# Decoder trunk: storing x later, and scaling its rows before the norm's factors are copied

**Profiler page.** The page is one execution under the profiler, slowest core; times in us unless marked ns, Lnnn a source line. Parts: engine busy times, 40 slices in busy tenths (PEclk is TensorE's granted clock), DMA queues, the critical chain, the costliest instruction groups (busy, mean ns, idle before and its releaser), DMA issues.

```text
span 1778.5 us, 29801 instructions
## 1 busy us (share of the span) xinstructions
PE 1750.6 (98%) x12362; PEld 1712.4 (96%) x12362; DVE 829.1 (47%) x909; ACT 496.6 (28%) x901; POOL 919.2 (52%) x492
## 2 busy tenths in 40 slices
PE   7999999999999999999999999999999999999998
PEld 6999999999999999999989998999999999999997
DVE  4733216353535254445837587444454444632213
ACT  6533101111111144556102135333333333201003
POOL 3697433333232332323437449988888886344550
PEclk9999999999999999999999999999999999999999
DMA  7242311212122424364733441223222222723112
GB/s 244 101 139 96 119 48 51 71 50 71 50 83 75 169 63 153 114 218 139 205 100 120 142 143 48 72 83 97 80 73 93 71 71 83 280 74 123 58 59 96
DMA packets 166947, 187.89 MB, mean 106 GB/s; under 512 B 7225, under 2 KB 143665, under 8 KB 166873
## 3 DMA queue, kind: packets, MB, share of 16 engines
q1 hardware_dynamic: 139008, 144.27, 25.2%
q10 hardware_dynamic: 27865, 42.56, 7.0%
HBM read 133.05 MB, written 53.76 MB: 105 GB/s over the span
## 4 chain that ended last, share of the span: by engine, by line
PE 48%; DVE 3%; ACT 1%; POOL 1%; issue 0%; DMA 0%; DVEq 0%; ACTq 0%; SPq 0%
PE pair_ps L1053 24%; PE unit_ps L992 19%; PE unit_ps L1424 4%; POOL slots_b L876 0%; DVE s_lo L2088 0%; DVE a_lo L2088 0%; DVE wide L2560 0%; DVE temp L2558 0%; DVE q_b L2382 0%; POOL mixed L867 0%; PE task_banks L1310 0%; DMA a_lo<-h_spill 0%; PE unit_ps L1433 0%; PE task_banks L1311 0%; DMA out_y_prompt<-y_row 0%
## 5 line engine op out<-in xcount | busy, mean ns | idle before, releaser
L992 PE MATMUL unit_ps<-a_hi,w_part 128*128 128x344 f32 x2976 | 601.5, 327 | 3.6 <-DVE a_lo L2074 3.3
L860 POOL TENSOR_TENSOR w_part<-w_raw,consts 128x1024 fp32r<-128x1024 f32 (+1 forms) x77 | 184.7, 2398 | 643.6 <-PE unit_ps L992 621.0
L992 PEld LDWEIGHTS unit_ps<-a_hi,w_part 128*128 128x128 f32 x2976 | 485.3, 189 | 12.9 <-issue 9.7
L992 PE MATMUL unit_ps<-a_lo,w_part 128*128 128x344 f32 x1488 | 315.9, 320 | 0.0
L992 PEld LDWEIGHTS unit_ps<-a_lo,w_part 128*128 128x128 f32 x1488 | 251.4, 189 | 0.0
L1053 PE MATMUL pair_ps<-a_hi,slots_a 128*128 128x258 f32 x1344 | 226.6, 283 | 3.4 <-DVE a_lo L2088 1.6
L863 POOL TENSOR_TENSOR w_part<-w_raw,w_part 128x1024 fp32r<-128x1024 f32 (+1 forms) x79 | 207.8, 2630 | 15.6 <-DVE a_lo L2074 9.7
L1053 PEld LDWEIGHTS pair_ps<-a_hi,slots_a 128*128 128x128 f32 x1344 | 189.3, 190 | 4.5 <-DVE a_lo L2088 1.8
L992 PE MATMUL unit_ps<-b_hi,w_part 128*128 128x344 f32 x720 | 133.4, 320 | 0.0
L1053 PE MATMUL pair_ps<-a_lo,slots_b 128*128 128x258 f32 x672 | 122.4, 284 | 1.4 <-issue 1.3
L2097 DVE TENSOR_TENSOR h_out<-pair_ps,snap 128x516 f32<-128x516 f32 x56 | 38.9, 694 | 172.8 <-ACT snap L1525 112.5
(11 more groups left out here) (283 smaller groups left out, 2892.6 us busy)
## 6 DMA issues: line engine op xcount, KB each, us to landing
w_raw<-in_w_in SPq DMA_DIRECT2D x46, 512.0 KB, 3.8
h_spill<-h_out SPq DMA_DIRECT2D x11, 1032.0 KB, 4.9
raw_a<-in_w_gate_up SPq DMA_DIRECT2D x11, 1024.0 KB, 6.9
raw_b<-in_w_gate_up SPq DMA_DIRECT2D x11, 1024.0 KB, 5.1
gate_spill<-stage ACTq DMA_DIRECT2D x16, 516.0 KB, 2.8
a_lo<-h_spill SPq DMA_DIRECT2D x15, 516.0 KB, 5.3
w_raw<-in_w_down SPq DMA_DIRECT2D x16, 448.0 KB, 3.5
att_in<-att_spill ACTq DMA_DIRECT2D x3, 2048.0 KB, 9.0
```

Of the source, the lines that this page charges most:

```text
L860: pool.tensor_tensor(part[:, 0], raw, one, ALU.mult).then_inc(w_high, 1)
L992: mm = pe.matmul(unit_ps[s][:, n, 0:PIECE], w_part[:, slot, w, k0 + by * k, :], x[:, k, n * PIECE:(n + 1) * PIECE], start=(k == 0 and part ...
```

**Timings so far.**

| what | value |
|---|---|
| time, median of 3 runs | 1780.31 us (1780.12 to 1780.61) |
| profiled execution: its time, its span | 1780.31 us, 1778.5 us |
| TensorE matmul busy | 1750.6 us, 98% |
| VectorE, ScalarE, GpSimd busy | 829.1, 496.6, 919.2 us |
| mean granted clock of TensorE | 0.997 |
| TensorE busy, 20 to 35 us | 11.80 of 15 us |
| TensorE busy, 35 to 80 us | 45.00 of 45 us |
| TensorE busy, 80 to 1700 us | 1612.71 of 1620 us |

**Task.**

```python
def _rms_norm(x, g):
    x32 = x.astype(jnp.float32)
    y = x32 * lax.rsqrt(jnp.mean(x32 * x32, axis=-1, keepdims=True) + RMS_EPS)
    return (y * g.astype(jnp.float32)).astype(x.dtype)

def _token_mix(hn, w_in, w_ret_branch, w_att_branch, w_out, ret_s0, kv_bufs):
    ...
    proj = hn @ w_in
    rq, rk, rv, rg, aq, ak, av, gr, ga = jnp.split(proj, np.cumsum(COL_SIZES)[:-1].tolist(), axis=-1)
    ...
    merged = jax.nn.sigmoid(gr) * r_branch + jax.nn.sigmoid(ga) * a_branch
    return merged @ w_out, ret_s1, new_kv

def _trunk(...):
    for l in range(DEPTH):
        ...
        hn = _rms_norm(x, norm_mix[l])
        y, s1, kv = _token_mix(hn, ...)
        x = x + y
        hn = _rms_norm(x, norm_ffn[l])
        gate, up = jnp.split(hn @ w_gate_up[l], 2, axis=-1)
        x = x + (jax.nn.silu(gate) * up) @ w_down[l]
    y = _rms_norm(x, norm_final)
```

**Change tried.** Three things are reordered. SyncE issues all four early weight loads ahead of the store of x, where the last two came behind it; each load still waits for the split that frees its buffer. ScalarE does its wait for the store and the scaling of the lower four rows ahead of the copies of the norm's factors, where it was behind them. VectorE makes the first of its two sets of sums ahead of the take of unit 0 and of the wait for the factors. No operation is added or taken away. `load` is the helper that holds a load back: `wait(sp, w_split, pl.n(j) - 1)`, then the transfer to buffer `j % 2`; `U_EARLY` is 0, so `Place(0)` and `Place(U_EARLY)` are the same.

```diff
--- before.py
+++ after.py
@@ -603,13 +603,12 @@
                     sp.dma_start(x_row[0:SAMPLES, r, :], a["x_sample"][:, 0, :]).then_inc(x_loaded[r], 16)
                 if t == X_ROWS:
                     load(Place(0), 0, KT, w_in[:, :, cols[0]:cols[0] + P])
-            load(Place(U_EARLY), 1, KT, w_in[:, :, cols[1]:cols[1] + P])
+            for j in range(1, 4):
+                load(Place(0), j, KT, w_in[:, :, cols[j]:cols[j] + P])
 
             for b in range(2):
                 sp.wait_ge(task_free[b], CHUNKS + 1)
             sp.dma_start(x_spill.rearrange("k p t -> p k t"), wide[:]).then_inc(x_spilled, 16)
-            for j in range(2, 4):
-                load(Place(U_EARLY), j, KT, w_in[:, :, cols[j]:cols[j] + P])
 
             def in_load(x, raw, t):
 
@@ -1500,6 +1499,10 @@
             for n, c in ((P, slice(0, CHUNKS)), (SAMPLES, slice(CHUNKS, CHUNKS + 1))):
                 act.activation(x_factor[0:n, c], x_factor[0:n, c], ACT.Sqrt, scale=1.0 / D,
                                bias=const("eps", n)[:, 0:1]).then_inc(x_root, 1)
+            act.wait_ge(x_spilled, 16)
+            for k in range(KH):
+                act.wait_ge(a_ready, k + 1)
+                act.activation(wide[:, k, :], wide[:, k, :], ACT.Copy, scale=gains[:, 0, k:k + 1]).then_inc(in_scaled, 1)
             for j, tiles in enumerate(X_NORM):
                 n = min(len(tiles) * P, TOKENS - tiles[0] * P)
                 c = tiles[0] * P
@@ -1545,10 +1548,6 @@
                 act.activation(out, raw, ACT.Copy).then_inc(in_high, 1)
 
 
-            act.wait_ge(x_spilled, 16)
-            for k in range(KH):
-                act.wait_ge(a_ready, k + 1)
-                act.activation(wide[:, k, :], wide[:, k, :], ACT.Copy, scale=gains[:, 0, k:k + 1]).then_inc(in_scaled, 1)
             early_gate(0)
             two = (slice(0, 2), slice(2, 4))
             upper = (slice(KH, KH + 2), slice(KH + 2, KT))
@@ -2109,10 +2108,11 @@
             step.settle()
             two = (slice(0, 2), slice(2, 4))
             upper = (slice(KH, KH + 2), slice(KH + 2, KT))
-            for b in range(2):
-                dve.wait_ge(task_free[b], T_RET // 2)
-            staged(Place(U_EARLY), 0, 0)
             for i in range(2):
+                if i == 1:
+                    for b in range(2):
+                        dve.wait_ge(task_free[b], T_RET // 2)
+                    staged(Place(U_EARLY), 0, 0)
                 dve.wait_ge(in_scaled, 2 * i + 2)
                 a11, a12 = wide[:, two[i], first], wide[:, upper[i], first]
                 a21, a22 = wide[:, two[i], second], wide[:, upper[i], second]
```

**Forecast.** The prediction took TensorE to bound the stretch from 35 to 80 us; 10.5 us of waiting plus 3.1 us of half clock made 13.6 us, giving 1793.9 us, range 1789.5 to 1797.0 us.

**Effect.** New time over old: 1.0074, so slower.

| | before | changed |
|---|---|---|
| time, median | 1780.21 us (6 runs) | 1792.99 us (6 runs, 1792.27 to 1794.38) |
| profiled execution: its time, its span | 1780.31 us, 1778.5 us | 1793.64 us, 1791.8 us |
| TensorE busy, 35 to 50 us | 15.00 of 15 us | 7.62 of 15 us |
| granted clock of TensorE, 50 to 60 us | 1.00 | 0.55 |
| mean granted clock | 0.997 | 0.993 |

The changed kernel is slower: ratio 1.0074, 95% interval 1.0060 to 1.0086, or 12.8 us.

What follows compares the result with a forecast made beforehand.

Steps and rivals of the forecast that it cites:

- TensorE bounds the stretch, so VectorE's earlier sums shorten nothing: From 35 to 80 us TensorE is busy for all 45 us, so VectorE's earlier sums shorten no wait.
- The store leaves at about 34.8 us and lands at 48.7 us: On SyncE, the spill of x leaves behind the fourth load at about 34.8 instead of 20.2 us, landing 13.9 us later.
- a faster transfer without the first two loads beside it: At the spill's transfer: a smaller miss, 1790 us instead of 1793.9 us; no chance of its own given.
- ScalarE's wait and scaling hold the copies of the norm's factors: ScalarE's first factor copy ends at 53.5 us, so TensorE's third factor task slips from 43.0 us by 10.5 us.
- Half clock behind the gap costs 3.1 us: TensorE after the new gap: 6.2 us at half clock, costing 3.1 us, as after 3.3 us idle before 23.2 us.
- Nothing is given back later: TensorE's later units and products find operands ready, so the whole 13.6 us loss stays.
- its one way to the other side: The spill lands before TensorE's factor tasks, so factor copies are not held: about 1780 us; chance within 0.2%: 0.04.

**Why the prediction was right.**

The prediction said 1793.9 us; 1792.99 us was measured, 12.8 us above the kernel before. The main cause is the load of the fourth weight block ahead of the store of x (the spill). SyncE works its list in order, and that load waits for GpSimd's second split, which ends at 33.9 us; so the store leaves at 34.4 us instead of 20.2 us. The run that shows it: with that one load put behind the store again, and everything else of the change kept, the kernel took 1779.83 us against 1779.69 us.

Step by step:

- *TensorE bounds the stretch, so VectorE's earlier sums shorten nothing.* Right. In the run with only the fourth load put back behind the store, the sums are early, the store is in time, and the time is that of before, within 0.1%.
- *The store leaves at about 34.8 us and lands at 48.7 us.* Right. It left at 34.42 us and released ScalarE and VectorE at 48.55 us. The transfer took 14.1 us where it had taken 13.9 us. The prediction had named, as a way to a smaller loss, a faster transfer without the first two loads beside it; but only one load of 512 KB was beside the store before (the third, issued at 20.63 us), and one is beside it now (the fourth, issued at 33.95 us), so that there was no load less beside it.
- *ScalarE's wait and scaling hold the copies of the norm's factors, and TensorE's third factor task slips by 10.5 us.* Right for the changed kernel: it slipped from 43.01 us to 53.27 us, 10.26 us.
- *Half clock behind the gap costs 3.1 us, as behind the first gap.* The mechanism was there, the size smaller and not the same each time. TensorE worked at 0.50 from 53.27 us to about 59.0 us, and unit 1 lost 2.67 us from the restart to its end; in a second trace of the same kernel it was at 0.50 for 4.6 us and lost 2.14 us. With 96 matmuls put into the gap, their results thrown away, the clock stayed at 1.00 and that stretch took 8.41 us instead of 11.02 us, against 8.35 us in the kernel before. The kernel's median did not show this gain (1792.49 us with it and without, in two comparisons), and with 90 extra matmuls three of four executions were slower for a reason that stays open. The 10.26 us and the 2.67 us together are the 12.93 us by which unit 1 ended later, and 12.8 us were measured.
- *Nothing is given back later, as the later units find their operands ready.* Right. Of the 12.8 us, all are there by the end of unit 1 (12.93 us), and from 60 to 200 us TensorE was busy for 139.89 us in the kernel before and for all 140 us in the changed one.

The Trainium skill, in "TensorE: Matmul & The Clock Gate", section "HAM oscillation — how this bites in real kernels", reckons the penalty as the time spent at the low clock times (1 - 1.2/2.4). By that page's rule the 5.8 us at 0.50 would cost 2.9 us and the 4.6 us of the second trace 2.3 us, both estimates; the traces give 2.67 and 2.14 us, so they nearly agree. Where the difference of about 0.2 us comes from is not shown. It is not a wait for ScalarE's second copy: that ended at 53.59 us, and TensorE came to the task that needs it at 54.42 us.

What the prediction did not see is that the copies of the norm's factors were not the only thing that the late store could hold. It named that hold, and its one way to the other side was that the copies would not be held. With ScalarE's copies moved ahead of the wait again, and the rest of the change kept, that hold was gone and the time was still 1793.55 us against 1779.69 us: TensorE stood 11.9 us before unit 2 instead, because VectorE frees unit 0's bank only behind its own wait for the store and its sums. In the changed kernel this second hold lay hidden behind the first: VectorE was done with unit 0 at 57.5 us, while unit 1 ran until 64.3 us. So the price was right for the path that the prediction described, but the loss did not hang on that path alone. With the orders of ScalarE and VectorE both as before and only the loads moved, the kernel still took 1789.15 us against 1779.69 us, with gaps of 2.2 and 4.4 us before units 2 and 3.

So the moves on ScalarE and VectorE decide where the late store hurts and how much: 9.5 us without them, 13.9 us with VectorE's alone, 12.8 us with both. They cost nothing when the store is in time. The loads with ScalarE's move alone were not tried, so that its share is not known by itself.

**What to carry to other kernels.**

A queue that issues transfers in order hands every wait of an item to all that stand behind it: before a load is moved ahead of a store, look at what the load itself waits for (here a split that waits for all eight of VectorE's `a_lo` blocks, and cost 12.8 us of the kernel), not at how small the transfer is. When a late transfer holds an engine, undoing the first hold that the trace shows may only uncover the next; go up the chain to the item that is late. And where the old trace shows no wait of the bound engine in a stretch, work moved ahead there can gain nothing (here VectorE's earlier sums, with the store in time: 1779.83 us against 1779.69 us).

**What the runs showed of the hardware.**

- The half clock behind a gap does not have one length. In the kernel before, it lasted 6.2 us behind a gap of 3.3 us. In two traces of the changed kernel it lasted 5.8 us behind 10.6 us of idleness and 4.6 us behind 11.2 us. Behind a gap of 2.2 us, with only the loads moved, the clock stayed at 1.00; behind the 4.4 us gap of the same run the clock went down only after the restart (0.82 between 69 and 70 us) and came back at about 73.0 us; and behind the 11.9 us gap that stood before unit 2 when ScalarE's copies went ahead of its wait, it came back within 3 us of the restart at 62.87 us:

```profile
64.00:65.00 1.00, 1.00 (x5) 1.00 (x4) 0.97 (x2) 0.76 (x1) 1.00 (x1) 0.50 0.61 219
65.00:66.00 1.00, 1.00 (x6) 1.00 (x6) 1.00 (x1) 1.00 (x2) 0.74 (x1) 0.66 0.98 400
66.00:67.00 1.00, 1.00 (x8) 1.00 (x7) 0.96 (x2) 0.26 (x1) 0.00 (x0) 1.00 0.01 0
```

- VectorE's sums of 128 by 1,032 take 1.23 us alone and up to 3.33 us beside a split on GpSimd, and the split up to 3.36 us beside them where it takes about 2.4 us alone. The Trainium skill, in "SBUF — State Buffer", section "Who interferes with whom", says that a VectorE instruction with two inputs in SBUF contends with one of GpSimd that reads SBUF, and that ScalarE never waits for either. The traces agree: the sums have two such inputs, and ScalarE's four scalings took 4.30 us beside a split (from 49.63 us, with ScalarE's copies ahead of its wait), as they did without one. They also show both partners stretched, not one alone: in the kernel before, a sum from 52.49 us took 3.32 us and the split from 51.36 us took 3.36 us.
- VectorE's scalings, with one such input each, can be stretched as well, but not always. With ScalarE's copies ahead of its wait, three of the four took 0.75 us and the last, begun after a split that ran from 51.12 us, took 2.85 us. With the fourth load put back behind the store, all four took 0.74 us, and the split that began beside them at 36.74 us took 3.71 us.
